# Adding the two halves of the experts' u products on TensorE, with gelu read from the bank

## The edit

The copy of the second half now writes fp32r into the tile that later holds the high part of the gated activations (the same bytes as before, under another type). TensorE adds it to the first half in the bank by a product with a 128 x 128 identity in fp32r, which stands two pieces into the next pass; VectorE's sum is gone. ScalarE's gelu reads the bank and writes SBUF, and a bank is free for its next pass once that gelu is done. The banks are used four in turn through all three ranges, with the first and last two passes of a later range in the pair of banks that its neighbouring stages leave free. The identity is rounded to fp32r in place by a ScalarE copy during the first block, so transposes after it read it under that type, and the f32 type elsewhere.

```diff
+    identr = at("identr", 72, [128, 128], F32R)
+    eye = [ident[:, :], ident[:, :], identr[:, :].bitcast(F32), identr[:, :].bitcast(F32)]
...
     def u_of(r, i):
-        return (0, 1, 6, 7)[i % 4] if r == 0 and i < FOUR else u_bank(r) + i % 2
+        n = RANGES[r][1] - RANGES[r][0]
+        if r == 0:
+            return (0, 1, 6, 7)[(i - n + 2) % 4]
+        if i < 2 or i >= n - 2:
+            return u_bank(r) + (i if i < 2 else i - n + 2)
+        return (4 - u_bank(r)) + (i - 2) % 4
+
+    def u_before(r, i):
+        return max((b for b in range(i) if u_of(r, b) == u_of(r, i)), default=None)
...
-        e.copy(S_[:, i, :], bank[u_of(r, i)][:, TD:2 * TD]).then_inc(S("u_part"), 1)
-
-    def dve_u_sum(e, r, s):
-        i, left = divmod(s - 6, 4)
+        e.copy(ah[:, i, :], bank[u_of(r, i)][:, TD:2 * TD]).then_inc(S("u_part"), 1)
+
+    def pe_u_sum(e, r, s):
+        i, left = divmod(s - 5, 4)
...
         e.wait_ge(S("u_part"), i0 + i + 1)
-        e.tensor_tensor(S_[:, i, :], S_[:, i, :], bank[u_of(r, i)][:, 0:TD], ALU.add).then_inc(S("u_sum"), 1)
+        e.matmul(bank[u_of(r, i)][:, 0:TD], identr[:, :], ah[:, i, :], start=False, stop=True,
+                 skip_group_check=True).then_inc(S("u_sum"), 1)
...
-        e.activation(S_[:, i, :], S_[:, i, :], ACT.Gelu_apprx_tanh).then_inc(S("s_gelu"), 1)
+        e.activation(S_[:, i, :], bank[u_of(r, i)][:, 0:TD], ACT.Gelu_apprx_tanh).then_inc(S("s_gelu"), 1)
...
-                if r == 0 and 4 <= i < FOUR + 2:
-                    e.wait_ge(S("u_sum"), i - 3)
-                elif i >= 2 and (r or i >= FOUR + 2):
-                    e.wait_ge(S("u_sum"), i0 + i - 1)
+                if r and i == 2:
+                    e.wait_ge(S("v_sum"), 8 * r)
+                if u_before(r, i) is not None:
+                    e.wait_ge(S("s_gelu"), i0 + u_before(r, i) + 1)
                 for q in range(4):
                     wide(e, P_U[r] + 4 * i + q, q, XA, bank[u_of(r, i)], TD)
                     if r == 0:
                         pe_choice(e, 64 + 4 * i + q)
+                    pe_u_sum(e, r, 4 * i + q)
                     pe_gates(e, r, 4 * i + q)
             for f in range(4):
                 if f == 0:
                     e.wait_ge(S("v_sum"), 8 * r)
+                    e.wait_ge(S("s_gelu"), i1 - 2)
                 elif f == 1:
-                    e.wait_ge(S("u_sum"), i1)
+                    e.wait_ge(S("s_gelu"), i1)
...
                     experts_out(e, r, f, i)
+                    if f == 0:
+                        pe_u_sum(e, r, 4 * n + i)
...
+        e.wait_ge(S("ntr"), 16)
+        e.copy(identr[:, :], ident[:, :])
...
-                dve_u_sum(e, r, s)
                 dve_gates(e, r, s)
...
-                if s < 4:
-                    dve_u_sum(e, r, n + s)
```

More of the change, by code:

```diff
@@ L357, in pe_norm_turn @@
                 c = q * 512 + j * 128
-                m = e.transpose(bank[b][:, j * 128:(j + 1) * 128], norm_tmp[i][:, tb, c:c + 128], ident[:, :])
+                m = e.transpose(bank[b][:, j * 128:(j + 1) * 128], norm_tmp[i][:, tb, c:c + 128], eye[i])
             m.then_inc(S("ntr"), 1)
@@ L383, in pe_keep @@
         for _ in range(KEEP[i][n]):
-            a = warm if (i, n) == (0, 0) else ident
-            e.matmul(bank[b][:, 0:128], a[:, :], a[:, :], start=True, stop=True)
+            a = warm[:, :] if (i, n) == (0, 0) else eye[i]
+            e.matmul(bank[b][:, 0:128], a, a, start=True, stop=True)
     def pe_norm_first(e, i, b):
@@ L1117, in pe_choice @@
                 for i, a in enumerate((fl[4], fl[5], fl[7])):
-                    m = e.transpose(bank[4][:, i * 128:(i + 1) * 128], a[:, :], ident[:, :])
+                    m = e.transpose(bank[4][:, i * 128:(i + 1) * 128], a[:, :], eye[3])
                 m.then_inc(S("d_tr"), 1)
@@ L1346, in act_gates @@
                   1.0 / 4096).then_inc(S("g_ev"), 1)
-    FOUR = 36
     def u_of(r, i):
-        return (0, 1, 6, 7)[i % 4] if r == 0 and i < FOUR else u_bank(r) + i % 2
+        n = RANGES[r][1] - RANGES[r][0]
[6 more added lines that the diff above has]
+        return max((b for b in range(i) if u_of(r, b) == u_of(r, i)), default=None)
     def act_u_part(e, r, s):
@@ L1545, in pe_end_turn @@
                 m = e.transpose(bank[y_bank(3, tb)][0:n, j * 128:(j + 1) * 128],
-                                yT[1][:, 4 + j, 128 * tb:128 * tb + n], ident[:, :])
+                                yT[1][:, 4 + j, 128 * tb:128 * tb + n], eye[3])
                 if j == 3:
@@ L1564, in pe_y_turn @@
                 m = e.transpose(bank[y_bank(f, tb)][0:n, j * 128:(j + 1) * 128],
-                                yT[f // 2][:, 4 * (f % 2) + j, 128 * tb:128 * tb + n], ident[:, :])
+                                yT[f // 2][:, 4 * (f % 2) + j, 128 * tb:128 * tb + n], eye[3])
             m.then_inc(S("y_tr"), 1)
```

## What the kernel has to compute

```
def peer(x, w_q, sub_keys, expert_u, expert_v):
    ...                                   # ids and gates g of 8 heads x 16 experts for each token
    def block(args):
        xt, it, gt = args
        u = jnp.take(expert_u, it, axis=0)
        act = jax.nn.gelu(jnp.einsum('td,tkd->tk', xt, u)) * gt
        v = jnp.take(expert_v, it, axis=0)
        return jnp.einsum('tk,tkd->td', act, v)
```

## Where the time went without the edit

| what | value |
|---|---|
| time, median of 3 runs | 2912.43 us (2911.45 to 2915.67) |
| profiled execution, its own time | 2913.45 us |
| its span in the profile | 2912.0 us |
| TensorE (PE) busy | 2866.7 us, 98% |
| VectorE (DVE) busy | 2069.3 us, 71% |
| ScalarE (ACT) busy | 1563.3 us, 54% |
| granted TensorE clock, mean | 0.999 |
| u passes of the three ranges | about 1564 to 1802, 1999 to 2202, 2495 to 2694 us |

### One profiled run, no edit

How to read it: one execution, slowest core, us unless ns; L and a number is a source line. 1 busy time by engine, 2 the same in 40 slices (tenths; PEclk the granted TensorE clock), 3 DMA queues, 4 the chain that set the end, 5 groups by cost and what they waited for, 6 DMA issues and landing times.

```text
span 2912.0 us, 45317 instructions
## 1 busy us (share of the span) xinstructions
PE 2866.7 (98%) x18442; PEld 2626.2 (90%) x18442; DVE 2069.3 (71%) x3151; ACT 1563.3 (54%) x2319; POOL 513.2 (18%) x348
## 2 busy tenths in 40 slices
PE   9999999999999999999999999999999999999998
PEld 8888888888888888899898899999999899999897
DVE  5566566666666445666689878988778987778986
ACT  4467755555555444577444556444556444556444
POOL 0011101111111000024110000443111343111631
PEclk9999999999999999999999999999999999999999
DMA  7544455555556554555654656898777898767994
GB/s 263 177 156 145 148 185 188 188 188 186 184 184 217 198 189 172 195 179 176 232 189 160 211 198 208 314 360 332 242 238 243 307 356 320 239 237 256 343 336 152
DMA packets 105658, 654.52 MB, mean 225 GB/s; under 512 B 12526, under 2 KB 13806, under 8 KB 37870
## 3 DMA queue, kind: packets, MB, share of 16 engines
q1 hardware_dynamic: 80684, 561.44, 54.9%
q0 software_dynamic: 24768, 90.19, 8.6%
HBM read 646.29 MB, written 4.19 MB: 223 GB/s over the span
## 4 chain that ended last, share of the span: by engine, by line
PE 82%; DVE 10%; ACT 3%; DMA 3%; issue 2%; SPq 0%; ACTq 0%; DVEq 0%
PE ps L304 26%; PE ps L305 13%; PE ps L1431 9%; PE ps L326 6%; PE ps L328 6%; PE ps L327 6%; PE ps L1433 4%; DVE loR L286 4%; PE ps L316 3%; PE ps L315 3%; PE ps L317 3%; DMA ring<-in_u_rows_dram,idx 2%; DVE ring L1492 1%; ACT hiR L278 1%; DVE hl L1413 1%
## 5 line engine op out<-in xcount | busy, mean ns | idle before, releaser
L286 DVE TENSOR_TENSOR loR<-raw,hiR 128x1024 fp32r<-128x1024 f32 x1017 | 1257.2, 1242 | 718.2 <-ACT hiR L278 715.3
L278 ACT CAST hiR<-raw 128x1024 fp32r<-128x1024 f32 x1026 | 1070.2, 1050 | 789.6 <-PE ps L305 261.3
L304 PE MATMUL ps<-XA,hiR 128*128 128x428 f32 (+1 forms) x3936 | 1316.0, 386 | 11.9 <-DVE loR L286 11.0
L305 PE MATMUL ps<-XA,loR 128*128 128x214 f32 (+1 forms) x3936 | 1070.6, 272 | 0.0
L304 PEld LDWEIGHTS ps<-XA,hiR 128*128 128x128 f32 x3936 | 739.5, 188 | 113.7 <-DVE loR L286 7.5
L305 PEld LDWEIGHTS ps<-XA,loR 128*128 128x128 f32 x3936 | 748.5, 190 | 0.6
L1431 PE MATMUL ps<-hl,hiR 128*128 128x428 f32 x2048 | 635.2, 372 | 10.3 <-DVE loR L286 10.1
L1433 PE MATMUL ps<-hl,loR 128*128 128x214 f32 x2048 | 535.4, 261 | 0.0
L1431 PEld LDWEIGHTS ps<-hl,hiR 128*128 128x128 f32 x2048 | 385.6, 188 | 32.5 <-issue 12.1
L1433 PEld LDWEIGHTS ps<-hl,loR 128*128 128x128 f32 x2048 | 391.2, 191 | 0.2 <-issue 0.2
L1471 POOL DMA_INDIRECT ring<-in_u_rows_dram,idx x86 | 135.9, 1580 | 621.6 <-DVE ring L1492 545.1
(11 more groups left out here) (309 smaller groups left out, 3336.2 us busy)
## 6 DMA issues: line engine op xcount, KB each, us to landing
raw<-in_u_dram SPq DMA_DIRECT2D x128, 1024.0 KB, 4.9
raw<-in_v_dram SPq DMA_DIRECT2D x128, 1024.0 KB, 7.2
raw<-in_w_up_dram SPq DMA_DIRECT2D x86, 1024.0 KB, 4.9
raw<-in_w_down_dram SPq DMA_DIRECT2D x43, 1024.0 KB, 4.8
raw<-in_w_in_qk_dram SPq DMA_DIRECT2D x32, 1024.0 KB, 4.9
raw<-in_w_out_dram SPq DMA_DIRECT2D x32, 1024.0 KB, 4.9
raw<-in_w_in_dram SPq DMA_DIRECT2D x24, 1024.0 KB, 4.9
raw<-in_w_in_v_dram SPq DMA_DIRECT2D x16, 1024.0 KB, 5.0
```

The source lines that it names most:

```text
L278: e.copy(hiR[:, r:r + 2, :], raw[n % NR][:, q:q + 2, :]).then_inc(S("hi"), 1)
L286: e.tensor_tensor(loR[:, r:r + 2, :], raw[n % NR][:, q:q + 2, :], hiR[:, r:r + 2, :].bitcast(F32), ALU.subtract).then_inc(S("lo_pool" if p ...
L304: e.matmul(both, wh, X.hl[:, :, k, 0:nt], start=(k == 0), stop=False, skip_group_check=True)
L305: m = e.matmul(dst[:, 0:nt], wl, X.h[:, k, 0:nt], start=False, stop=(k == KC - 1), skip_group_check=True)
```

## Timing with the edit

Change in run time: +0.61%.

The changed kernel takes 2931.31 us (2929.13 to 2935.10, 6 runs) against 2912.09 us for the kernel before in the same comparison: a ratio of 1.0061, 95% interval 1.0048 to 1.0074, so 0.6% slower: about 18 us by the ratio, 19.2 us by the two medians. Its profiled execution spans 2928.0 us, 16.0 us more than that of before.

A forecast was written before the change was run, and what follows sets the result against it. The prediction took TensorE to set the pace in the u passes: 12.8 us of added products less 2.6 and 0.7 us gave 9.5 us, so about 2922 us, 0.3% slower, with a range of 2916 to 2931 us.

The forecast's parts named there:

- the 9 us that the prediction allowed for weight loads or switches that might show: Identity products on TensorE: a showing load or switch would add up to 0.07 us each, at most 9 us.
- TensorE sets the pace of the u passes, so the sum taken from VectorE is worth little: Three stretches of u passes: removing 128 VectorE sums of 0.371 us, 47.4 us in all, is mostly off the path.
- Each product costs the step of a 214-column product, 0.10 us, 12.8 us in all, its weight load hidden: TensorE in the u passes: 128 identity products at the present short product's step, 0.10 us, add 12.8 us.
- A lighter VectorE gives back 3.3 us where the choice of experts fills it: About seven passes before 1640 us: seven sums give back 2.6 us, seven identity products fall into idle time, 0.7 us.
- ScalarE's copy has 2.5 us before TensorE asks for it, so no new waits: ScalarE's copy before the identity product: two pieces of the next pass, eight pairs or 2.5 us, leave no new waits.
- The other side, all 10.7 us of the old waits vanishing: Lighter VectorE removes all 10.7 us of low-half waits and some v-pass waits, ending near 2912 us; chance of faster 0.04.
- Four banks leave room for the gelu: Banks of the u passes: four in turn leave room for ScalarE's gelu, so no new waits are expected.

## Afterwards

### Why the prediction was right on the direction and the price, and wrong on the waits

The forecast was 2922 us, 9.5 us or 0.3% slower, with a range from 2916 to 2931 us; measured were 2931.31 us against 2912.09 us, a ratio of 1.0061 (1.0048 to 1.0074). Two things make up the outcome: 128 identity products on the engine that sets the pace, 12.4 us, and two waits of 5.17 us that TensorE never had before, with a slower clock behind each, about 6.3 us net of the shorter waits that went away. That is the 18.7 us by which the three u stages grew together; the v stages gave 2.8 us back, and the two profiles differ by 16.0 us. The forecast of 9.5 us is about half of what was measured, and that the time still fell at the top of the range was luck: the range has room above for the 9 us that the prediction allowed for weight loads or switches that might show, and those did not show; waits that were forecast as absent filled the place.

- **TensorE sets the pace of the u passes, so the sum taken from VectorE is worth little: right.** In the second and third u stage TensorE was never idle, before or after. VectorE's busy time there fell by 11.5 and 10.9 us, and the stages grew by 4.46 and 4.32 us.
- **Each product costs the step of a 214-column product, 0.10 us, 12.8 us in all, its weight load hidden: right.** The two stages give 0.104 and 0.103 us each. With the products left out and the waits kept, the kernel took 2918.38 us, and the three u stages shrank by 3.33, 4.58 and 4.49 us, 12.4 us together. The 0.07 us that the prediction allowed for a switch did not appear. The Trainium skill, page "TensorE: Matmul & The Clock Gate", section "Back-to-back issue gap", gives N/2.4 + 2.5 ns as the gap of an isolated matmul of N columns at full clock. For 214 columns that makes 92 ns, an estimate from that page; the trace's 104 ns, in a stream where each product has its weight load, is somewhat more, and it decides.
- **A lighter VectorE gives back 3.3 us where the choice of experts fills it: right as a net size, once it was freed of the waits.** With the product placed one pass later in the first range, that u stage took 240.4 us against 239.2 us before: 4.5 us of products less 3.3 us. Of these, 2.3 us are idle time that went away (10.7 to 8.4 us); that the rest came by the prediction's way, products falling into idle time, is not shown. That kernel took 2923.21 us, near the 2922 us that the prediction gave for a kernel without the waits.
- **ScalarE's copy has 2.5 us before TensorE asks for it, so no new waits: this step failed.** It priced the room in ordinary passes and did not ask what stands ahead of the copy in ScalarE's program. Twice that is the exp of the choice of experts, for whose input from VectorE ScalarE stood 8.63 and 5.84 us, then a table load of 1.28 us and a gelu. ScalarE's stall was there before as well, 10.5 us from one copy to the next. Before, the copy's reader was VectorE, which never stood idle for it (0.0 us before its 128 sums), as VectorE itself was computing the exp's input at that time, and TensorE went on with later passes, with waits of at most 2.2 us for low halves. Once the sum was an instruction of TensorE, everything behind it stood still, 5.17 us each time. The waits for low halves fell from 10.7 to 2.7 us in exchange, so TensorE's idle time rose by just 2.4 us; but two long stops replaced ten short ones of at most 2.2 us, and after each long one TensorE ran at 1.2 GHz for 5 and for 10 pairs, 3.9 us. Moving only the product's place by one pass took away both waits and the slow stretches, 8.7 us in that stage and 8.1 us of the kernel's time; with VectorE's sum back in the first range alone the kernel took 2921.59 us, 9.7 us less than the changed one. That is the missing part of the forecast. How it divides between waits and clock was not tested by itself: with the products left out and the waits kept, 1.8 us of the 6.6 us by which the first u stage stayed longer were idle time, and 4.8 us slower products.
- **The other side, all 10.7 us of the old waits vanishing: did not come.** Even with the late product, TensorE was idle for 8.4 us of the first u stage.
- **Four banks leave room for the gelu: right.** In the changed kernel TensorE had no wait for a gelu's bank; with the product and the gelu a pass later it had two, of 1.2 us each. With VectorE's sum back everywhere and only the order of the banks, the wait for the gelu and the rounded identity left, no expert stage was longer than before in the profile; the kernel's time, ratio 1.0008 (0.9997 to 1.0018), leaves room for a cost of up to 5 us.

What stays open: why the v stages lost 2.8 us in the changed kernel's profile. It went with shorter waits for low halves there (10.1 to 7.6 us), but with VectorE's sums back in place these stages were nearly as short (663.8 us against 665.8 before, with 8.8 us of such waits), so VectorE's relief is not shown to be the reason; the kernel before has one profile only.

### What to carry to other kernels

Work moved onto the pacing engine costs its step times its count, and that is easily read from the starts of like instructions; the part that is easily missed is the wait that comes with it (here about 6.3 us beside 12.4 us). An in-order engine that now consumes a result inherits every delay of the producer's queue: look for the longest stall ahead of the producing instruction over the whole program (here an exp behind a decoding chain), not for its usual lead, and place the consumer behind that. Count the clock behind a wait as well as the wait: here the long waits mostly took the place of short ones, and the slower products behind them cost more than the idle time that was added (3.9 against 2.4 us in the changed kernel's profile).

### What was not expected of the hardware

- A single idle stretch of 5.17 us was followed by 5 pairs at half speed (0.57 us a pair) the first time and 10 pairs the second time, though both waits were equally long; the mean granted clock was 0.92 and 0.83 in the two slices of 20 us. With the product left out, the same two waits (5.12 and 5.17 us) were followed by ten and by eight pairs.
- The clock could also fall behind waits of at most 2.2 us: with VectorE's sums back in all ranges, the slice from 1580 to 1600 us shows 0.83, where the kernel before shows 1.00 with waits as short. The stage was equally long (239.19 and 239.22 us); VectorE was busy for 19.62 us of that slice in both kernels.
- An identity product in fp32r that adds into a bank between two products of a running accumulation in another bank costs no more than its neighbours of the same width, 0.10 to 0.11 us.
